# Attention heads in bursts between the weight chunks of two projections, the norm's root at the sum

## What was changed

All of the first half becomes one stream of 116 weight chunks and 16 `ada_w` chunks, unrolled. The input projection goes by groups of heads (B, half of C, A, the other half of C), with panels of 512 columns and one of 256. The heads run as a pipeline: burst b stands ahead of chunk `BURST[b]` and holds the transposes of head b, the scores of head b-1, the turned or summed weights of head b-3, the output of head b-4, and every other time the transposes of two finished heads. The output projection is summed in three groups (B, A, C), and each group's panel is added to x with the group's root as a factor. The roots of the norm of x and of the norm of the sum are applied behind the products in the same way (`take_in`, `stage_u`), so that the transposes of x start as soon as a quarter of x is there. The context tokens of the latent projection take only the columns that are used, and the last 8 chunks of `ada_w` go to that projection. The loads of the bias table stay in the queue of the weights, now behind weight chunk 16.

```diff
+CTX_COLS = {1: (Q_RANK - 448, 2 * 448 - Q_RANK), 2: (0, Q_RANK + KV_RANK + ROPE - 2 * 448)}
...
+TILE_B, TILE_C1, TILE_A, TILE_C2 = range(4)
+TILE_W = [1536, 1536, 768, 1536]
+IN_PANELS = [(TILE_B, 0, BQ, W), (TILE_B, W, BK, W), (TILE_B, 2 * W, BV, W),
+             (TILE_C1, 0, CQ, W), (TILE_C1, W, CK, W), (TILE_C1, 2 * W, CV, W),
+             (TILE_A, W, AK, W // 2), (TILE_A, 0, AQ, W),
+             (TILE_C2, 0, CQ + W, W), (TILE_C2, W, CK + W, W), (TILE_C2, 2 * W, CV + W, W)]
...
+GROUPS = [(4, 4), (0, 4), (8, 8)]
+OUT_PANELS = [(g, n) for g in (GROUP_B, GROUP_A, GROUP_C) for n in range(D // W)]
+OUT_AT = [IN_AT[-1] + sum(GROUPS[g][1] // CK_T for g, _ in OUT_PANELS[:q]) for q in range(len(OUT_PANELS) + 1)]
+N_FIRST = OUT_AT[-1]
...
+S_BEHIND, U_BEHIND, V_BEHIND, M_BEHIND = 1, 3, 4, 5
+N_BURSTS = HEADS + M_BEHIND
+BURST = ([19 + 3 * k for k in range(8)] + [43 + 5 * k // 2 for k in range(8)] + [63 + 2 * k for k in range(8)]
+         + [79 + 23 * k // 12 for k in range(N_BURSTS - 24)])
+QK_READY = {0: IN_AT[2], 8: IN_AT[5], 16: IN_AT[8], 24: IN_AT[10]}
+STAGE_AT = [max(BURST[max(k - PAIR, 0)] if k >= PAIR else 0, QK_READY[k // 8 * 8]) for k in range(HEADS)]
+FIRST_ADA = [20 + 3 * m for m in range(2 * CH)]
+FIRST_ADA_TURNS = [47, 72]
+GROUP_MEAN_AT = [BURST[12] + 1, BURST[28] + 1, BURST[36] + 1]
+X_TURN_AT = [OUT_AT[8 + n + 1] + 1 for n in range(D // W - 1)]
...
+MLA_IN_ORDER = turn_order(MLA_PANELS * CH, [2 * CH + 2 * m for m in range(CH)])
...
-        n_first = Norm(norm_signals, [xres[:, i, :] for i in range(TT)], xn_first, stats(0, TT), h_hi, h_lo, KT,
...
+        def first_chunk(pe, c, first, last, kt0, width, half, a_hi, a_lo):
+
+            at = first_at(c)
...
+            w_hi, w_lo = (wide(v, slot) if width < W else v[:, slot, :, :] for v in (hi, lo))
+            for k in range(nk):
+                for tok in range(TT):
+                    a = [v(kt0 + k)[:, tok * P:(tok + 1) * P] for v in (a_hi, a_lo)]
+                    for s, (x, w) in enumerate(((a[0], w_hi), (a[0], w_lo), (a[1], w_hi))):
+                        mm = pe.matmul(ps[:, PAIR * half + tok, 0:width], x, w[:, k, :],
+                                       start=first and k == 0 and s == 0, stop=last and k == nk - 1 and s == 2)
+            mm.then_inc(chunks_used, 1 + ada_behind(at))
...
+        def turn_x(pe, norm, n):
+
+            for m in range(PAIR):
+                g = PAIR * n + m
+                if g >= TURN_BANKS:
+                    pe.wait_ge(x_lo_done, norm * CH + g - TURN_BANKS + 1)
+                for k in range(CK_T):
+                    kt = g * CK_T + k
+                    for i in range(TT):
+                        mm = pe.transpose(ps[:, 4 + g % TURN_BANKS, (k * TT + i) * P:(k * TT + i + 1) * P],
+                                          xres[:, i, kt * P:(kt + 1) * P], ident)
+                mm.then_inc(x_turned, 1)
...
+        def x_high(act, norm, n):
+
+            for g in range(PAIR * n, PAIR * n + PAIR):
+                act.wait_ge(x_turned, norm * CH + g + 1)
+                for k in range(CK_T):
+                    kt = g * CK_T + k
+                    ins = act.activation(h_hi[:, kt, :], ps[:, 4 + g % TURN_BANKS, k * SEQ:(k + 1) * SEQ], ACT.Identity,
+                                         scale=x_gain(norm, kt))
+                ins.then_inc(x_hi_done, 1)
...
+        def x_low(dve, norm, n):
+
+            for g in range(PAIR * n, PAIR * n + PAIR):
+                dve.wait_ge(x_hi_done, norm * CH + g + 1)
+                for k in range(CK_T):
+                    kt = g * CK_T + k
+                    ins = dve.scalar_tensor_tensor(h_lo[:, kt, :], ps[:, 4 + g % TURN_BANKS, k * SEQ:(k + 1) * SEQ], x_gain(norm, kt),
+                                                   h_hi[:, kt, :].bitcast(F32), ALU.mult, ALU.subtract)
+                ins.then_inc(x_lo_done, 1)
...
-        n_mix = Norm(norm_signals, [xn_mix[:, i, :] for i in range(TT)], xn_mix, stats(2, 6), h_hi, h_lo, KT,
...
-        n_ffn = Norm(norm_signals, [xres[:, i, :] for i in range(TT)], xn_ffn, stats(8, TT), h_hi, h_lo, KT,
...
             def stage_head(h):
-                pool.wait_ge(qk_turned, h.n + 1)
...
+
+                if h.n >= PAIR:
+                    pool.wait_ge(qk_turned, h.n - PAIR + 1)
+                pool.wait_ge(proj_taken, h.qk_panel + 1)
+                if h.kind != "b":
+                    pool.wait_ge(heads_root, h.norms)
+                for m, (c0, norm) in enumerate(((h.q, h.q_norm), (h.k, h.k_norm))):
+                    to, v = stage[:, h.slot, :, m, :], proj[h.tile][:, :, c0:c0 + HD]
+                    if h.kind == "b":
+                        pool.tensor_copy(to, v).then_inc(staged, 1)
+                    else:
+                        pool.tensor_tensor(to, v, hrs[:, :, norm:norm + 1].to_broadcast([P, TT, HD]), ALU.mult).then_inc(staged, 1)
...
+            def take_in(p):
+
+                tile, to, _, width = IN_PANELS[p]
+                banks = ps[:, PAIR * first_half(p):PAIR * first_half(p) + TT, :]
+                act.wait_ge(chunks_used, used(first_at(IN_AT[p + 1])))
+                for i in range(TT):
+                    ins = act.activation(proj[tile][:, i, to:to + width], banks[:, i, 0:width], ACT.Identity,
+                                         scale=x_stats(0)[2][:, i:i + 1])
+                ins.then_inc(proj_taken, 1)
...
+            def qk_columns(h):
+
+                act.wait_ge(qk_turned, h.n + 1)
+                if h.n >= PAIR:
+                    act.wait_ge(scored, h.n - PAIR + 1)
+                act.activation(qkt[:, h.slot, 0, :], ps[0:HD, 4, 0:SEQ], ACT.Identity,
                                scale=HD ** -0.5 if h.kind == "b" else gqk[:, int(h.kind == "c"):int(h.kind == "c") + 1])
-                act.activation(qkt[:, h.slot, 1, :], ps[HD:2 * HD, h.slot, 0:SEQ], ACT.Identity).then_inc(qk_ready, 1)
+                act.activation(qkt[:, h.slot, 1, :], ps[HD:2 * HD, 4, 0:SEQ], ACT.Identity).then_inc(qk_ready, 1)
...
+            for c in range(N_FIRST):
+                for b in bursts_at(c):
+                    if b < HEADS:
+                        qk_columns(heads[b])
+                    if mix_pair(b) is not None:
+                        mix_high(mix_pair(b))
+                    if headed(b, U_BEHIND, "b"):
...
+                           .then_inc(bias_stored, 16)
...
+                for p in range(len(IN_PANELS)):
+                    if IN_AT[p + 1] == c + 1:
+                        if p == 0:
+                            act.wait_ge(x_root, 1)
+                        if IN_PANELS[p][0] == TILE_C1:
+                            act.wait_ge(bias_stored, 2 * 16)
+                        take_in(p)
+                for b in bursts_at(c):
+                    if headed(b, S_BEHIND, "ac"):
+                        soft_exp(headed(b, S_BEHIND, "ac"))
+                    if headed(b, S_BEHIND, "b") and b % 2 == 0:
+                        stick_logs(b // 2 - 1)
...
+                    act.wait_ge(attn_added, 8 + n + 1)
+                    panel_squares(act, 1, n, x_squares[:, :])
...
-            def stage_u(n, which, used_chunks):
...
+                ins.then_inc(u_staged[which], 1)
 
...
+            def add_out(q):
+
+                g, n = OUT_PANELS[q]
+                half = first_half(len(IN_PANELS) + q)
+                dve.wait_ge(mix_root, g + 1)
...
+                    ins = dve.scalar_tensor_tensor(v, ps[:, PAIR * half + i, :], group_stats(g)[2][:, i:i + 1], v, ALU.mult, ALU.add)
+                ins.then_inc(attn_added, 1)
...
-            def in_turn(i, peeled=False):
-                def before(j):
-                    if peeled and j < CH:
-                        norm_ahead(pe, n_first, j)
-                    if j == IN_TURN:
-                        pe.wait_ge(lo_split, i * len(IN_ORDER) + C_IN + IN_ORDER.index((True, CH - 1)) + RING + 1)
-                        turn_ada(pe, i, (0,), 5)
-
-                for q in range(IN_PANELS):
-                    pe.wait_ge(proj_taken, i * IN_PANELS + q + 1)
-                    panel_by_tokens(pe, C_IN, i, IN_ORDER, q * CH, h_hi, h_lo, pair(q % 2), W_IN, before=before)
-
-            in_turn(0, True)
-            with pe.Fori(1, IN_TURNS) as i:
...
+            def burst(b):
+
+                if mix_pair(b) is not None:
+                    turn_mix(mix_pair(b))
+                elif b < HEADS and b > M_BEHIND + 1:
+                    pe.wait_ge(mix_lo_done, mix_pair(b - 1) + 1)
+                if b < HEADS:
+                    turn_qk(heads[b])
+                if headed(b, S_BEHIND, "abc"):
+                    scores(headed(b, S_BEHIND, "abc"))
+                if headed(b, U_BEHIND, "ac"):
+                    soft_turn(headed(b, U_BEHIND, "ac"))
+                if headed(b, U_BEHIND, "b"):
+                    stick_sum(headed(b, U_BEHIND, "b"))
+                if headed(b, V_BEHIND, "abc"):
+                    head_out(headed(b, V_BEHIND, "abc"))
...
```

(194 more changed lines are left out.)

821 lines of the change are left out of this document (430 added, 391 removed).

## What the kernel has to compute

```python
def first_half(x):                                  # cut from the reference, weights left out of the arguments
    h = rmsnorm(x, attn_norm) @ w_in                # 2048 -> 5376
    # A: 8 query heads on 2 key heads, banded softmax with sinks; B: 8 heads, stick-breaking;
    # C: 16 heads, dilated softmax. 64 channels a head; q and k of A and C are normed head by head.
    a, b, c = attend_A(h), attend_B(h), attend_C(h)
    mix = concat(rmsnorm_of_each(a, b, c)) * mix_out_gain
    x = x + mix @ w_out                             # 2048 -> 2048
    return x                                        # then rmsnorm(x, ffn_norm) @ w_up, ...
```

## Baseline

| | before |
|---|---|
| median of 3 runs | 2546.51 us (2543.93 to 2547.01) |
| profiled execution, own time | 2546.89 us |
| profiled execution, span | 2545.1 us |
| TensorE (PE) busy | 2406.7 us, 95% |
| VectorE (DVE) busy | 1675.7 us, 66% |
| ScalarE (ACT) busy | 1061.8 us, 42% |
| GpSimd (POOL) busy | 70.6 us, 3% |
| mean granted TensorE clock | 0.957 |
| read from HBM | 426.16 MB, 169 GB/s over the span |

### One profiled run, no edit

How to read it: one execution, slowest core, us unless ns; L and a number is a source line. 1 busy time by engine, 2 the same in 40 slices (tenths; PEclk the granted TensorE clock), 3 DMA queues, 4 the chain that set the end, 5 groups by cost and what they waited for, 6 DMA issues and landing times.

```text
span 2545.1 us, 33903 instructions
## 1 busy us (share of the span) xinstructions
PE 2406.7 (95%) x11316; PEld 2014.4 (79%) x11316; DVE 1675.7 (66%) x2395; ACT 1061.8 (42%) x1667; POOL 70.6 (3%) x110
## 2 busy tenths in 40 slices
PE   7799999989999999999998999999899799999998
PEld 6699777877887877777876888888788688889976
DVE  6477665558778778677775766658677643556644
ACT  5466564445555554533343222222321443444333
POOL 1011210000000000000000000000000000000000
PEclk9899856999999999999998999999999899999999
DMA  6977500646666666577772644545565243512244
GB/s 219 211 235 230 168 1 1 197 150 227 201 225 226 202 224 225 184 267 247 244 241 95 197 148 161 164 148 192 191 197 191 87 132 102 157 58 74 72 133 138
DMA packets 226794, 430.35 MB, mean 169 GB/s; under 512 B 13791, under 2 KB 61143, under 8 KB 225144
## 3 DMA queue, kind: packets, MB, share of 16 engines
q1 hardware_dynamic: 223704, 419.00, 51.4%
q10 hardware_dynamic: 2688, 9.83, 1.1%
q0 software_dynamic: 288, 0.11, 0.0%
HBM read 426.16 MB, written 2.72 MB: 169 GB/s over the span
## 4 chain that ended last, share of the span: by engine, by line
PE 65%; issue 18%; DVE 7%; DMA 6%; ACT 3%; SPq 1%; DVEq 0%; POOL 0%; ACTq 0%; POOLq 0%
PE ps L508 48%; PE ps L518 9%; DMA raw<-in_w_down 3%; DVE lo L456 2%; DVE ada_acc L485 2%; ACT hi L452 1%; PE ps L539 1%; DMA raw<-in_w_in 1%; DVE ustage L1405 1%; PE ps L1878 1%; PE ps L613 1%; PE ps L1752 1%; DMA raw<-in_ada_w 1%; PE ps L1740 1%; PE ps L1751 1%
## 5 line engine op out<-in xcount | busy, mean ns | idle before, releaser
L452 ACT ACTIVATE hi<-raw 128x1024 fp32r<-128x1024 f32 x616 | 647.6, 1059 | 1162.5 <-PE ps L508 623.7
L456 DVE TENSOR_TENSOR lo<-raw,hi 128x1024 fp32r<-128x1024 f32 x616 | 744.6, 1223 | 548.3 <-ACT hi L452 545.6
L508 PE MATMUL ps<-hi,h_hi 128*128 128x512 f32 (+1 forms) x1472 | 578.0, 393 | 29.3 <-DVE lo L456 25.8
L508 PE MATMUL ps<-lo,h_hi 128*128 128x512 f32 (+1 forms) x1472 | 572.2, 389 | 0.0
L508 PE MATMUL ps<-hi,h_lo 128*128 128x512 f32 (+1 forms) x1472 | 572.2, 389 | 0.0
L485 DVE SCALAR_TENSOR_TENSOR ada_acc<-raw,csil,ada_acc 128x512 f32<-128x512 f32 x720 | 491.1, 747 | 2.4 <-DMA raw<-in_ada_w 1.9
L508 PEld LDWEIGHTS ps<-hi,h_hi 128*128 128x128 f32 x1472 | 278.8, 189 | 89.1 <-DVE lo L456 33.4
L508 PEld LDWEIGHTS ps<-hi,h_lo 128*128 128x128 f32 x1472 | 278.6, 189 | 54.1
L508 PEld LDWEIGHTS ps<-lo,h_hi 128*128 128x128 f32 x1472 | 278.8, 189 | 51.5
L508 PE MATMUL ps<-hi,g_hi 128*128 128x512 f32 x352 | 141.1, 401 | 3.9 <-DVE lo L456 3.8
L508 PE MATMUL ps<-hi,g_lo 128*128 128x512 f32 x352 | 139.3, 396 | 0.0
(11 more groups left out here) (281 smaller groups left out, 3136.9 us busy)
## 6 DMA issues: line engine op xcount, KB each, us to landing
raw<-in_ada_w SPq DMA_DIRECT2D x192, 512.0 KB, 4.3
raw<-in_w_up SPq DMA_DIRECT2D x176, 512.0 KB, 4.5
raw<-in_w_down SPq DMA_DIRECT2D x88, 512.0 KB, 5.1
raw<-in_w_in SPq DMA_DIRECT2D x96, 448.0 KB, 4.4
raw<-in_pool_w_in SPq DMA_DIRECT2D x64, 512.0 KB, 4.0
raw<-in_mla_w_in SPq DMA_DIRECT2D x56, 448.0 KB, 3.5
raw<-in_w_out SPq DMA_DIRECT2D x32, 512.0 KB, 4.8
raw<-in_pool_w_out SPq DMA_DIRECT2D x32, 512.0 KB, 4.7
```

The costliest lines, as they stand in the source:

```text
L452: act.activation(hi[:, slot, :, :], raw[:, slot, :, :], ACT.Copy).then_inc(hi_split, 1 + ada)
L456: dve.tensor_tensor(lo[:, slot, :, :], raw[:, slot, :, :], hi[:, slot, :, :].bitcast(F32), ALU.subtract).then_inc(lo_split, 1)
L508: mm = pe.matmul(ps[:, bank, 0:width], a[:, kt0 + k, tok * P:(tok + 1) * P], w[:, slot, k, 0:width], start=first and k == 0 and s == 0, st ...
```

## Expected

TensorE was taken as the limit nearly throughout where the change acts, outside the half-clock attention. Gains of 61, 13, 8, 6 and 2 sum to 90 us, so 2456; waits inside bursts bring it to 2460, range 2425 to 2495.

## On the chip

Faster: a run takes 2.4% less time than it did.

The changed kernel takes 2487.57 us (median of four runs, 2486.06 to 2487.71) beside 2546.76 us (2543.93 to 2551.73): a ratio of 0.9764, 95% interval 0.9747 to 0.9781, 59 us less. The profiled execution took 2487.71 us, its span is 2485.9 us.

The account below looks back on a forecast made before the run.

Parts of the forecast that it names:

- the waits inside the bursts: Interleaved bursts: a few waits, as five engines hand on in fixed order, bring the forecast from 2456 to 2460 us.
- Main cause: Attention between the projections: put in bursts between weight chunks, its 141 us at clock 0.57 become 80, a gain of 61.
- The heads' own price: Attention bursts: 133 us busy at 0.57 is about 76 at full clock, plus 4 for handovers, counted as 80 us.
- The wide panels: Panels of 512 columns: 1152 matmuls at 0.205 us become 960 at 0.220 and 96 of 256 columns at 0.20, gain 6.
- The latent projection: Second projection: narrowed context columns and eight added ada chunks, left at a net gain of 2 us.
- The start and the norm at the sum: First weight matmul near 13 us instead of 26.4, gain 13; feed-forward norm between the projections goes behind the sum, gain 8.
- The wait for the bias load: Bias load, still issued while weights stream: its 19.2 us hold on TensorE stays.
- The strongest other side: Interleaved stretch: bursts make TensorE wait, about 400 us at clock 0.75 cost 133 us, giving about 2590; slower given 0.04.

## Afterwards

### Why the prediction was right, and where its steps missed

The forecast was 2460 us (2425 to 2495), a gain of about 87 us; the kernel takes 2487.57, a gain of 59. The mechanism was right; one of its terms, the waits inside the bursts, was sized far too small. That the time still lies in the range owes something to luck: ahead of the feed-forward some 40 us of the forecast gain are missing, and 11 us that it had not counted came in the second block.

- **Main cause, as forecast.** The 32 attention heads used to stand alone between the two projections, 141 us at a mean granted clock of 0.57. Run in bursts between weight chunks, they share a stretch with dense matmuls that runs at 1.00 (180 of 180 us busy from 300 to 480 us). With the same bursts placed one behind the other between the projections, and nearly all else of the change kept, the kernel took 2565.1 us, 77 us more, and was 0.7% slower than the kernel before. The 77 us are what the places of the bursts are worth to this pipeline, not the gain over the old order of the heads.
- **The step that failed: "a few waits inside bursts", sized at 4 us without a row behind it.** TensorE waited 24.5 us, 5 to 8 us at each of the four pairs of stick-breaking heads, and the clock from 100 to 260 us was 0.90. The cause is the order of VectorE's program: the step that finishes a pair's weights was queued behind the split of the next weight chunk and an ada chunk, and started 4.8 to 5.5 us after its input was there. With that one step put ahead of the split the waits fell to 4.7 us, the clock rose to 0.99 and the kernel took 2464.3 us, 23 us less. That VectorE simply had too much to do is ruled out by the same run, in which it was busy for 113.6 of the 160 us instead of 93.2 and the splits of the weights were not late. With the ada chunks moved instead, so that the step stood behind the split alone, the waits still came to 14.2 us, and the time did not change (ratio 0.9767, against 0.9764).
- **The heads' own price was about right.** The forecast counted 80 us at full clock. From 300 to 420 us, without a wait, 358 weight products at 0.2335 us make 83.6 us, the 16 tiny products of one ada turn 1.9, and the remaining 34.5 us hold 15 heads: 2.3 us each. That makes an estimate of 74 us for 32, if the 8 stick-breaking heads, of which that stretch holds none, cost as much as the others.
- **The wide panels were sized wrongly, by 6 us.** The forecast took 0.220 us for a product of 512 columns, by dividing a window's busy time by all 445 instructions; 48 of these were transposes and ada products. (Its 0.205 for 448 columns, which divides a whole window by a mixed count, came out right by luck: the timeline has 0.204.) The timeline spaces the wide products by 0.2335 us (12 in 2.80 us) and those of 256 columns by 0.119 (forecast 0.20): 960 x 0.2335 + 96 x 0.119 = 235.6 us against 1152 x 0.204 = 235.0. The forecast had 6 us of gain there; there is none.
- **The latent projection was sized wrongly, by 11 us the other way.** The forecast left it at a net gain of 2 us; that stage and the heads behind it gained 13.5. Most of it is the narrowed context columns: with all 448 columns multiplied again the kernel lost 9 to 11 us, and the stage grew from 176.8 to 188.4 us. 96 products of 384 columns at 0.174 us and 96 of 192 at 0.112, instead of 192 at 0.204, give 11.7. Waits of 4.2 us for the projection's output, which stood in the trace before, are gone too.
- **The start and the norm at the sum went as described.** The first weight matmul came at 12.5 us instead of 26.4 (forecast 13), although its first 12 products came only every 0.43 us. That is the spacing of such products at a granted clock of 0.50, the level of 1.2 GHz, from 196.2 to 198.3 us; the profile lists 1.00 for the start itself. Before, TensorE's last product of the output projection and the first of the feed-forward lay 10 us apart, 525.5 to 535.6 us, for the norm; after, their starts are 0.23 us apart, at 490.71 and 490.94. The wait for the bias load stayed, as forecast: 18.1 us against 19.2.
- **The strongest other side**, the clock falling in the whole interleaved stretch at a cost of 133 us, did not occur: it fell only around waits of TensorE, and from 300 to 449 us, with heads between the chunks throughout, it was 1.00.

Ahead of the feed-forward the forecast had 88 us, less the 4 for waits, and the trace has 44.6. With VectorE's step moved ahead of the split, the feed-forward began 67.0 us earlier than before, so that order accounts for 22 us of the difference; the wide panels account for 6. The remaining 15 or so stay open: the 4.7 us of waits that are left at the pairs are among them, and the 12 slow products of the start (2.3 us more than at 0.2335) and 3.6 us of early waits for splits of weights, but no run told the parts from each other.

### What to carry to other kernels

Work that a narrow chain of engines does at half clock can be worth hiding between dense matmuls. Here its busy time scaled to the full clock (76 us) was a fair estimate of its price there (about 74). What decided the rest was the program order of one engine, so for every hand-over look at what stands ahead of the step in the queue of the engine that gives it, and at what that itself waits for. An edit of one engine's order can move the hold-up to the next: with ScalarE's logarithms put first as well, the kernel took 2467.8 us and gained nothing more. When one product is priced, take the spacing of consecutive starts in the timeline, not busy time divided by a count that mixes shapes. Columns that nobody reads cost time here like the others: 9 to 11 us for 64 and 256 unread columns of 448 in two panels.

### What the runs showed of the hardware that was not expected

A product of 192 columns came every 0.11 us and one of 256 every 0.119, although the load of its stationary operand is recorded with 0.19 us: loads and products of neighbours overlap more than I had priced (0.20 for 256 columns). The Trainium skill ("TensorE: Matmul & The Clock Gate", section "Architectural detail") says that a matmul can begin before its weight load completes; the spacing agrees with that. Its section "Back-to-back issue gap" gives columns / 2.4 + 2.5 ns as the isolated gap of a matmul, an estimate of 0.216 us for 512 columns, and about 0.131 us for a stream of loads and matmuls; the trace has 0.2335 in these three-part float32 products, and the measurement decides.

In the kernel before, TensorE ran the short matmuls of the heads without a gap from 350 to 400 us, and the granted clock was 0.50 all the while. After the change it ran them between dense products, from 300 to 449 us and again without a gap, and the granted clock was 1.00.
